# Expert weights in 8 KB pieces, one whole matrix per ring unit, and output projections token tile by token tile

**Profiler page.** One profiled execution on the slowest core, in us unless ns is written; L12 is line 12 of the kernel. 1 busy time (PEld: TensorE's weight loads), 2 busy tenths in 40 slices (PEclk: granted clock), 3 DMA queues, 4 the chain that ended last, 5 costly groups with the idle time before them and its releaser, 6 DMA issues.

```text
span 1049.8 us, 11031 instructions
## 1 busy us (share of the span) xinstructions
PE 849.7 (81%) x4150; PEld 491.1 (47%) x4150; DVE 341.5 (33%) x770; ACT 180.5 (17%) x437; POOL 89.8 (9%) x130
## 2 busy tenths in 40 slices
PE   4999759999989767867766898999997677766666
PEld 4888326486457323333323546548645233322232
DVE  2699995203131112221113136320323122211123
ACT  3100003202111001001002325420212100100012
POOL 2597000000000000000000004400000000000000
PEclk9999879999989888888888999999996898888898
DMA  8796322404437999999999550043131999999993
GB/s 270 220 340 211 121 80 81 160 1 147 177 124 236 408 410 409 410 410 410 410 404 359 165 168 33 22 158 123 41 122 41 387 409 409 410 410 410 410 409 146
DMA packets 99948, 264.20 MB, mean 252 GB/s; under 512 B 9104, under 2 KB 34706, under 8 KB 99902
## 3 DMA queue, kind: packets, MB, share of 16 engines
q1 hardware_dynamic: 99710, 262.91, 67.0%
q10 hardware_dynamic: 192, 0.68, 0.2%
HBM read 262.53 MB, written 1.05 MB: 251 GB/s over the span
## 4 chain that ended last, share of the span: by engine, by line
PE 54%; DMA 26%; DVE 14%; SPq 2%; issue 2%; ACT 1%; POOL 1%; POOLq 0%; DVEq 0%; ACTq 0%
DMA ring<-in_moe_w_down_dram 14%; PE bank L1585 13%; DMA ring<-in_moe_w_up_dram 11%; DVE scratch L1183 10%; PE bank L1573 7%; PE bank L1767 5%; PE bank L1802 5%; PE bank L1745 5%; PE bank L1811 4%; PE bank L1909 2%; SPq L676 2%; PE bank L1685 1%; PE bank L1620 1%; PE bank L1882 1%; PE bank L1826 1%
## 5 line engine op out<-in xcount | busy, mean ns | idle before, releaser
L1767 PE MATMUL bank<-ring,scratch 128*32 128x512 f32 x1024 | 144.1, 715 | 69.9 <-DMA ring<-in_moe_w_up_dram 69.9
L1802 PE MATMUL bank<-ring,scratch 128*32 128x512 f32 x512 | 78.4, 768 | 51.3 <-DMA ring<-in_moe_w_down_dram 43.0
L1767 PEld LDWEIGHTS bank<-ring,scratch 128*32 128x32 f32 x1024 | 39.6, 127 | 165.5 <-issue 165.2
L1585 PE MATMUL bank<-ring,hT 128*128 128x512 f32 x256 | 110.6, 592 | 0.0
L1183 DVE SCALAR_TENSOR_TENSOR scratch<-scratch,prmT 128x256 f32<-128x256 f32 x210 | 108.2, 579 | 1.1
L822 ACT ACTIVATE scratch<-bank 128x512 f32<-128x512 f32 (+3 forms) x86 | 44.7, 521 | 246.4 <-PE bank L1802 119.1
L1375 DVE TENSOR_TENSOR scratch<-scratch,bank 128x256 f32<-128x256 f32 x16 | 6.7, 421 | 219.3 <-ACT scratch L976 219.3
L1585 PEld LDWEIGHTS bank<-ring,hT 128*128 128x128 f32 x256 | 48.6, 190 | 59.6 <-issue 58.8
L1745 PEld LDWEIGHTS bank<-scratch,xhat 128*128 128x128 f32 x512 | 64.3, 206 | 14.9 <-issue 14.9
L1745 PE MATMUL bank<-scratch,xhat 128*128 128x128 f32 x512 | 66.2, 292 | 4.6 <-DVE scratch L1351 4.6
L1802 PEld LDWEIGHTS bank<-ring,scratch 128*32 128x32 f32 x512 | 20.2, 136 | 98.0 <-issue 87.4
(11 more groups left out here) (213 smaller groups left out, 901.3 us busy)
## 6 DMA issues: line engine op xcount, KB each, us to landing
ring<-in_moe_w_gate_dram SPq DMA_DIRECT2D x64, 1024.0 KB, 17.4
ring<-in_moe_w_up_dram SPq DMA_DIRECT2D x64, 1024.0 KB, 18.4
ring<-in_moe_w_down_dram SPq DMA_DIRECT2D x64, 1024.0 KB, 18.2
ring<-in_xa_wkv_dram SPq DMA_DIRECT2D x16, 1024.0 KB, 12.9
ring<-in_conv_w_in_dram SPq DMA_DIRECT2D x8, 1024.0 KB, 11.8
ring<-in_xa_wq_dram SPq DMA_DIRECT2D x8, 1024.0 KB, 8.6
ring<-in_xa_wo_dram SPq DMA_DIRECT2D x8, 1024.0 KB, 5.1
ring<-in_conv_w_out_dram SPq DMA_DIRECT2D x4, 1024.0 KB, 7.7
```

Of the source, the lines that this page charges most:

```text
L1585: ins = mm(b[:, :], lhsT=src[:, k, t * P:(t + 1) * P], rhs=unit(u0 + k // 4, 4, HALF)[:, k % 4, :], start=(k == 0), stop=(k == KD - 1))
L1767: ins = mm(b[e * SLOTS:(e + 1) * SLOTS, :].rearrange("p (g n) -> p g n", g=2), lhsT=xg[:, half * KD // 2 + k, q * QUAD + e, :], rhs=w[e // ...
L1802: ins = mm(bs[f][e * SLOTS:(e + 1) * SLOTS, :], lhsT=hmidT[:, c, e * SLOTS:(e + 1) * SLOTS], rhs=w[e][:, c, f * HALF:(f + 1) * HALF], star ...
```

**Starting point.**

| what | value |
|---|---|
| median of three runs | 1050.62 us (1046.99 to 1052.27) |
| the profiled execution: its time, its span | 1051.58 us, 1049.8 us |
| TensorE matmul busy | 849.7 us (81% of the span) |
| TensorE weight load busy | 491.1 us (47%) |
| VectorE busy | 341.5 us (33%) |
| ScalarE busy | 180.5 us (17%) |
| GpSimd busy | 89.8 us (9%) |
| moved by DMA | 264.20 MB, mean 252 GB/s |
| granted TensorE clock, mean | 0.902 |

**Reference program.**

```python
def hierarchical_moe(h, w_grp, b_grp, w_exp, b_exp, w_gate, w_up, w_down):
    ...
    y = jnp.zeros_like(xt)
    for e in range(N_EXPERTS):
        he = jax.nn.silu(xt @ w_gate[e]) * (xt @ w_up[e])
        y = y + combine[:, e:e + 1] * (he @ w_down[e])
    return y.reshape(shp)

def reference(...):
    h = x
    for i in range(DEPTH):
        hn = rms_norm(h, norm_mix[i])
        mix = conformer_conv(hn, ...) if i == 0 else mla(hn, ...)
        h = h + mix
        h = h + mem_cross_attention(rms_norm(h, norm_xa[i]), rms_norm(mem, norm_mem[i]),
                                    xa_wq[i], xa_wkv[i], xa_wo[i])
        h = h + hierarchical_moe(rms_norm(h, norm_ffn[i]), ...)
    return rms_norm(h, final_norm)
```

**Modification.** The program loads each expert matrix whole: the gate and up matrices as one contiguous piece of 8 KB in each partition instead of two of 4 KB, and the down matrix with rows 2p and 2p+1 in partition p instead of rows p and p+128 (the transposes of the middle result pick every second column to match). A quad's gate and up product waits for its eight units as it comes to each expert, and gives all eight slots back at its end. The four output tiles of the projections (cout, mw, xw0, xw1) are made token tile by token tile, both column halves of the first 128 tokens ahead of those of the second.

```diff
--- before.py
+++ after.py
@@ -93,11 +93,11 @@
 
 
 def _gate_up(q):
-    return [(w, q, pair, half) for half in range(2) for pair in range(QUAD // 2) for w in ("gate", "up")]
+    return [(w, q, e) for e in range(QUAD) for w in ("gate", "up")]
 
 
 FIRST_UNITS = _gate_up(0)
-TURN_UNITS = _gate_up(1) + [("down", q, e, 0) for q in range(QUADS) for e in range(QUAD)] + FIRST_UNITS
+TURN_UNITS = _gate_up(1) + [("down", q, e) for q in range(QUADS) for e in range(QUAD)] + FIRST_UNITS
 EPILOGUE_UNITS = TURN_UNITS[:-len(FIRST_UNITS)]
 
 
@@ -254,8 +254,8 @@
     tiles.add("xk1_3", "act")
 
     def add_out(name):
-        for f in range(NH):
-            for t in range(TT):
+        for t in range(TT):
+            for f in range(NH):
                 tiles.add(f"{name}_{f}_{t}", "dve")
 
     ALL_TILES = {o: tuple(sum(x[1] == o for x in PARTS[p]) for p in ("prologue", "turn", "epilogue")) for o in OWNERS}
@@ -467,7 +467,6 @@
             b.shifted = sem(f"slots_shifted{l}")
             for s, tag in ((a, ""), (b, "more_")):
                 s.l, s.turns, s.parts_of, s.bank0 = l, TURNS, ALL_TILES, 0
-                s.half_used = sem(f"{tag}half_used{l}")
                 s.picked, s.weighted, s.gate_ready = sem(f"{tag}picked{l}"), sem(f"{tag}weighted{l}"), sem(f"{tag}gate_ready{l}")
             sweeps.append((a, b))
 
@@ -551,13 +550,8 @@
 
         def unit_used(pl, what):
 
-            kind, quad, _, half = what
-            if kind == "down":
-                return pl.s.sem["filled"], pl.filled(f"yd{quad}_{NH - 1}")
-            if half:
-                return pl.s.sem["filled"], pl.filled(f"gu{quad}")
-            k = 1 if quad or pl.part == "prologue" else QUADS
-            return pl.s.half_used, pl.nth(k, (1, QUADS, QUADS - 1))
+            kind, quad, _ = what
+            return pl.s.sem["filled"], pl.filled(f"yd{quad}_{NH - 1}" if kind == "down" else f"gu{quad}")
 
         for l in range(2):
             behind = len(FIRST_UNITS) + sweeps[l][0].late
@@ -664,16 +658,10 @@
 
             def load_expert(s, what, group, slot):
 
-                kind, quad, which, half = what
-                if kind == "down":
-                    ex = group * EG + (quad * QUAD + which)
-                    src, dst = A["moe_w_down"][s.l, ex].rearrange("(k p) n -> p k n", p=P), unit(slot, FF // P, D)
-                else:
-                    ex = group * EG + (quad * QUAD + 2 * which)
-                    src = A[f"moe_w_{kind}"][s.l, bass.ds(ex, 2)].rearrange("e (p k) n -> p e k n", k=KD)
-                    src = src[:, :, half * KD // 2:(half + 1) * KD // 2, :]
-                    dst = unit(slot, UNIT).rearrange("p (e k n) -> p e k n", e=2, k=KD // 2)
-                sp.dma_start(dst, src).then_inc(s.landed[slot % RING], 16)
+                kind, quad, which = what
+                ex = group * EG + (quad * QUAD + which)
+                src = A[f"moe_w_{kind}"][s.l, ex].rearrange("(p k) n -> p (k n)", p=P)
+                sp.dma_start(unit(slot, UNIT), src).then_inc(s.landed[slot % RING], 16)
 
             def sweep(s, repeat=None):
 
@@ -1754,21 +1742,18 @@
                         for o in ("ga_dve", "ga_act"):
                             pe.wait_ge(s.sem[o], pl.value(pl.nth(0, s.parts_of[o], s.base[o])))
                             pe.nop()
-                    for half in range(2):
-                        if q == 0:
-                            ready_at(pe, pl, [], [f"ga0_{half}"])
-                        w = []
-                        for pair in range(QUAD // 2):
-                            slot = landed(("gate", q, pair, half))
-                            landed(("up", q, pair, half))
-                            w.append(ring[:, slot * UNIT:(slot + 2) * UNIT].rearrange("p (g e k n) -> p g e k n", g=2, e=2, k=KD // 2))
-                        for k in range(KD // 2):
-                            for e in range(QUAD):
-                                ins = mm(b[e * SLOTS:(e + 1) * SLOTS, :].rearrange("p (g n) -> p g n", g=2),
-                                         lhsT=xg[:, half * KD // 2 + k, q * QUAD + e, :], rhs=w[e // 2][:, :, e % 2, k, :],
-                                         start=(half == k == 0), stop=(half == 1 and k == KD // 2 - 1), skip_group_check=True)
-                        if half == 0:
-                            ins.then_inc(s.half_used, 1)
+                    w = []
+                    for k in range(KD):
+                        if q == 0 and k % (KD // 2) == 0:
+                            ready_at(pe, pl, [], [f"ga0_{k // (KD // 2)}"])
+                        for e in range(QUAD):
+                            if k == 0:
+                                slot = landed(("gate", q, e))
+                                landed(("up", q, e))
+                                w.append(ring[:, slot * UNIT:(slot + 2) * UNIT].rearrange("p (g k n) -> p g k n", g=2, k=KD))
+                            ins = mm(b[e * SLOTS:(e + 1) * SLOTS, :].rearrange("p (g n) -> p g n", g=2),
+                                     lhsT=xg[:, k, q * QUAD + e, :], rhs=w[e][:, :, k, :],
+                                     start=(k == 0), stop=(k == KD - 1), skip_group_check=True)
                     filled(ins)
 
                 def puts():
@@ -1790,12 +1775,12 @@
                         b, = ready_at(pe, pl, ["ht0"])
                         pe.wait_ge(s.sem["mid"], pl.value(pl.nth(0, s.parts_of["mid"], s.base["mid"])))
                     for c in range(FF // P):
-                        ins = nc.tensor.transpose(b[:, c * P:(c + 1) * P], hmid[:, q, c * P:(c + 1) * P], ident[:, :])
+                        ins = nc.tensor.transpose(b[:, c * P:(c + 1) * P], hmid[:, q, c::FF // P], ident[:, :])
                     filled(ins)
 
                 def downs(q):
                     bs = ready_at(pe, pl, [f"yd{q}_{f}" for f in range(NH)], [f"ht{q}"])
-                    w = [unit(landed(("down", q, e, 0)), FF // P, D) for e in range(QUAD)]
+                    w = [unit(landed(("down", q, e)), FF // P, D) for e in range(QUAD)]
                     for f in range(NH):
                         for c in range(FF // P):
                             for e in range(QUAD):
```

**Outcome.** The kernel now needs 1.6% more time.

The changed kernel takes 1067.58 us in the median (1064.18 to 1069.43, four runs) against 1050.99 us (1046.99 to 1052.27): a ratio of 1.0161, 95% interval 1.0123 to 1.0199, so 16.6 us slower. The profiled execution took 1069.43 us, with a span of 1067.7 us and a mean granted clock of 0.897.

A forecast was written before the change was run, and what follows sets the result against it. The prediction took the DMA engines to bound the two expert sweeps. To the time before it added 32 us of idle engines and 7 us of later restart, less 14 us for larger pieces: 25 us more, 1076 us, between 1050 and 1096.

The forecast's parts named there:

- The gain of the larger pieces: In the two expert sweeps, 8.2 KB pieces load at 424 GB/s, 2.47 us a unit instead of 2.56: about 14 us less.
- The idle time per product: DMA engines stand still 2.0 to 2.5 us behind each gate and up product, seven times a layer: 32 us more.
- the product behind the last landing: After an expert quad's last load lands, the new gate and up product still needs 9.4 to 9.9 us.
- The later restart after each layer's first product: In each layer's first product the first slots come free 3.5 us later: 7 us more together.
- The token-tile order: In the output projections, the new order moves none of the ends, since the last tile stays last: 0 us.
- The strongest way to the other side: In the sweeps, four open slots suffice and the rate rises: 1043 us; chance of faster by over 0.5%: 0.15.

**Why the prediction was right in sign and mechanism, and 8 us too high.**

**The outcome.** I forecast 1076 us, between 1050 and 1096; the kernel takes 1067.58 us, 16.6 us more than before. The main cause is the release of the ring's slots. A gate and up product frees all eight of its twelve slots only at its end, and the other four hold 9.9 us of transfers, so the DMA engines, which bound the sweeps, run dry once per product. With the larger pieces kept and the first four slots freed early the kernel took 1038.46 us, 29.1 us less. That kernel also makes the product by pairs of experts; with the release alone taken back in it, it took 1063.91 us. So the release is worth 25.5 us there. About 10 of them come from the first product of each layer, which takes 12.2 us by pairs and then gives its slots back 5.2 us later; most of the rest is idle time behind the other products. What the idle time cost in the changed kernel is read from its own trace, below.

**The gain of the larger pieces: right, somewhat too large.** A straight line through the pieces of 1 KB and 4 KB gave 424 GB/s and 2.47 us a unit. The trace shows 422 to 426 GB/s and a unit every 2.486 us, against 2.56 us. I put 14 us on it, from the 427 us in which DMA sets the pace. Two pairs of kernels that differ in the size of the pieces (and in the place of the rows that goes with it) gave 9.2 us (slots freed late) and 10.5 us (freed early). The Trainium skill's "DMA: Bandwidth & Descriptors", section "Why small descriptors are slow (HBM only)", names a fixed cost per packet. By that rule the rate still rises a little from 4 KB to 8 KB, and the trace agrees in the direction: 410 against 422 GB/s. That page's "Specifications" give about 358 GB/s as the HBM limit of one core, from a stack's 716 GB/s divided by two cores. The trace does not keep to it: the one core that the program uses loaded at 422 GB/s, and the measurement decides.

**The idle time per product: right mechanism, mis-sized.** I took 2.3 us for each of 14 products, 32 us. The intervals between landings of the changed kernel show 1.0 to 2.9 us lost in each of 15 places, 26.6 us in all, against the usual 2.486 us. The mis-sized term is the product behind the last landing. I took 9.4 to 9.9 us, a whole product with a cold half. It measured 8.40 to 9.97 us, 9.0 in the mean of 13, since six of its 64 matmuls are done as the earlier experts land. The clock is in that number: the granted clock was 0.50 (1.2 GHz) from 449 to 452 us after a wait of 3.09 us for a landing with two matmuls ahead of it, and 1.00 from 453 us on, and the mean over 448 to 457 us was 0.75.

**The later restart after each layer's first product: real, but hidden.** I added 7 us. In layer 0 the first load after it is issued at 327.01 us, where it was 323.59 us before, so it is indeed 3.4 us later, and so it is in layer 1 (7.1 us after the start of the product instead of 3.7 us). Yet the first down product starts at 355.50 us and not at 359.09 us. The restart of the kernel before was slow in itself, 326 GB/s from 330 to 340 us against 426 GB/s after the change. From the landing intervals that slow start cost 6.3 us in layer 0 and 3.8 us in layer 1, and the changed kernel lands the same units at its full rate but for 1.2 us. This is a gain that I left out of the sum, though the kernel before shows it in that stretch.

**Not in the sum at all: the last down product of a sweep starts cold.** Its weights are now loaded behind a dry spell, TensorE waits 5.06 us for them, and the product takes 5.80 us in layer 0 and 6.02 us in layer 1, where it took 3.64 us before: 4.5 us together.

**The ledger by these measurements:** 26.6 of idle, 4.5 of cold products and 7 of later restart, less 10.1 of slow start and 12.2 of rate (165 units at 0.074 us), is 15.8 us; measured are 16.6 us. The parts come from one trace each, and the list is not complete: four more late landings of the changed kernel, at its restarts and at the ends of its sweeps, add 4.5 us, and its first loads land 4.9 us after their issue instead of 6.1 and 5.4 us, which takes off 1.6 us. So the closeness of the ledger is in part luck. The same holds for the forecast: it had the idle time 5.4 us too large, and it left out a gain of 10.1 us and a loss of 4.5 us, which partly cancel.

**The token-tile order: right.** I gave it 0 us. Alone on the kernel before it took 1051.6 us, a ratio of 1.0010, interval 0.9992 to 1.0029.

**The strongest way to the other side** was that four open slots suffice, at 1043 us. They do not suffice in this order of work; when eight are open, the time is 1038.46 us.

**What my reasoning behind the prediction still had wrong.** I held that the late release costs only where a long product lies behind the last landing. In the kernel before, where the halves stay and only their slots come free together, that theory gave 1054 to 1059 us, and the kernel took 1081.81 us. I had counted the four open slots as full at the moment of the landing, but a landing is that of the slowest of 16 engines, and with units that hold halves of two experts the engines stood about 4 us apart, by the 16 increases of each transfer's semaphore. With whole matrices freed late it is about 1 us, and what that cost is part of the idle time measured above. That this spread explains the 1081.81 us is an argument from the trace; no run changed the spread by itself.

**Open.** Why the half layout (two experts to a unit, pieces of 4 KB at a pitch of 8 KB in DRAM) starts at 326 GB/s and drives the engines apart is not shown. The size of the pieces is not the reason: whole matrices in pieces of 4 KB start at 414 GB/s and stay within 2 us. The pitch was not tried by itself.

**What to carry to other kernels.**

In a kernel that its loads bound, compare two times: how long the transfers last that are still open while a consumer runs, and what passes from the landing that the consumer waited for until the next load moves data (the rest of the consumer, the issue, the start of the transfer). Freeing a group of buffers in two parts was worth 25 to 33 us here, more than twice the faster transfers. The kernel before already freed its buffers so, and with that kept the larger pieces took 12 us off it. Larger pieces are worth having as long as the grain of the release does not grow with them.

**What the runs showed of the hardware.**

- The rate of loads rises with the piece: 410 GB/s at 4 KB, 422 GB/s at 8 KB, or 2.560 and 2.486 us for 1.05 MB.
- The 16 engines that share every transfer can stand 7.7 us apart in the mean of a whole sweep at full rate. It depends on the layout of the loads (3.8 to 7.7 us with halves of two experts, 0.8 to 1.9 us with whole matrices), and neither the DMA share nor the rate shows it: the kernel before kept 410 GB/s at a share of 1.03.
- Two column groups of 32 at a time are not half as fast as four: 64 warm matmuls of 512 columns took 12.31 us by twos and 7.00 us by fours, 1.76 times as long.
